# Adding the attention bias on VectorE instead of with an identity matmul

**Trace summary.** How to read it: one execution, slowest core, us unless ns; L and a number is a source line. 1 busy time by engine, 2 the same in 40 slices (tenths; PEclk the granted TensorE clock), 3 DMA queues, 4 the chain that set the end, 5 groups by cost and what they waited for, 6 DMA issues and landing times.

```text
span 3516.9 us, 50112 instructions; the slowest of 8 cores (3510.6 to 3516.9 us)
## 1 busy us (share of the span) xinstructions
PE 3218.5 (92%) x17740; PEld 1539.5 (44%) x17740; DVE 1478.2 (42%) x3181; ACT 855.0 (24%) x1920; POOL 145.6 (4%) x266
## 2 busy tenths in 40 slices
PE   2545699999999999999999989999999999999997
PEld 1433344444444444444444535454444444444443
DVE  5565636656643222312225457657452212222225
ACT  2323314553023001011015125551141010010111
POOL 1000000000000000000000000000000000000000
PEclk9766799999999999999999999999999999999998
DMA  9746154687976544544444952325525443443442
GB/s 205 174 111 163 49 98 92 117 146 154 182 122 118 96 80 79 117 80 100 96 80 125 222 113 43 73 52 140 109 49 96 73 82 73 75 82 72 78 79 96
DMA packets 47903, 368.58 MB, mean 105 GB/s; under 512 B 5296, under 2 KB 5296, under 8 KB 10032
## 3 DMA queue, kind: packets, MB, share of 16 engines
q0 software_dynamic: 37584, 267.67, 42.7%
q1 hardware_dynamic: 10080, 97.72, 8.2%
HBM read 608.89 MB, written 24.12 MB: 180 GB/s over the span
## 4 chain that ended last, share of the span: by engine, by line
PE 83%; DVE 10%; issue 3%; ACT 2%; DMA 1%; DVEq 0%; ACTq 0%; SPq 0%; POOLq 0%
PE pb L847 54%; PE pb L789 12%; PE pb L543 4%; PE pb L833 3%; PE pb L837 2%; DVE Z L1228 1%; PE pb L624 1%; DMA ring<-w_u 1%; DVE xr L1236 1%; PE pb L561 1%; PE pb L748 1%; PE pb L800 1%; DVE tre L1228 1%; DVE P L1228 1%; PE pb L811 1%
## 5 line engine op out<-in xcount | busy, mean ns | idle before, releaser
L847 PE MATMUL pb<-hh,ring 128*128 128x512 bf16 x4096 | 889.3, 379 | 5.9 <-ACT hh L1166 5.9
L847 PE MATMUL pb<-hid,ring 128*128 128x512 bf16 x4096 | 887.3, 379 | 0.0
L847 PEld LDWEIGHTS pb<-hh,ring 128*128 128x128 bf16 x4096 | 400.3, 98 | 492.6 <-issue 13.5
L847 PEld LDWEIGHTS pb<-hid,ring 128*128 128x128 bf16 x4096 | 400.8, 98 | 482.2 <-issue 1.1
L1236 DVE SCALAR_TENSOR_TENSOR xr<-pb,mod,xr 128x512 f32<-128x512 f32 x320 | 240.3, 751 | 730.9 <-PE pb L847 729.2
L1228 DVE TENSOR_TENSOR hid<-rl 128x512 bf16<-128x512 f32 x256 | 177.3, 692 | 696.0 <-ACT rl L1187 695.8
L789 PE MATMUL pb<-h,ring 128*128 128x512 bf16 x2048 | 466.3, 381 | 0.0
L1187 ACT ACTIVATE rl<-pb 128x512 f32<-128x512 f32 x256 | 152.8, 597 | 1180.3 <-PE pb L847 1180.3
L789 PEld LDWEIGHTS pb<-h,ring 128*128 128x128 bf16 x2048 | 200.0, 98 | 242.6 <-issue 5.3
L543 PE MATMUL pb<-h,ring 128*128 128x512 bf16 x896 | 204.7, 390 | 27.9 <-DVE kz L1669 15.0
L847 PE MATMUL pb<-mg,ring 128*128 128x512 bf16 x1024 | 222.8, 379 | 1.1 <-DVE sqm L1236 1.1
(11 more groups left out here) (291 smaller groups left out, 2368.0 us busy)
## 6 DMA issues: line engine op xcount, KB each, us to landing
ring<-w POOLq DMA_DIRECT2D x128, 1024.0 KB, 8.4
ring_a<-w_ada POOLq DMA_DIRECT2D x48, 1024.0 KB, 12.5
xst<-xp SPq DMA_DIRECT2D x8, 2048.0 KB, 15.1
ring<-w_ga POOLq DMA_DIRECT2D x16, 1024.0 KB, 8.6
ring<-w_gs POOLq DMA_DIRECT2D x16, 1024.0 KB, 8.8
xr<-x SPq DMA_DIRECT2D x8, 2048.0 KB, 16.3
ring<-w_o POOLq DMA_DIRECT2D x16, 1024.0 KB, 11.1
xs<-x SPq DMA_DIRECT2D x16, 1024.0 KB, 5.2
```

Source lines behind the costliest of these rows:

```text
L847: mm = t.matmul(pb[b][:], lhsT=ring[i][:, kc, mc * 128:(mc + 1) * 128], rhs=src[:, kc, cols], start=kc == 0, stop=kc == 15)
```

**Timings so far.**

| what | value |
|---|---|
| median of 3 runs | 3519.91 us (3517.09 to 3802.82) |
| the profiled execution | 3518.48 us |
| span of its slowest core | 3516.9 us (all cores 3510.6 to 3516.9) |
| mean granted TensorE clock, that core | 0.963 |
| TensorE busy | 3218.5 us, 92% |
| VectorE busy | 1478.2 us, 42% |
| ScalarE busy | 855.0 us, 24% |
| TensorE's share of the chain that ended last | 83% |
| VectorE's share of it | 10% |

**Computes.**

```python
def _sliding_window_attention(q, k, v, sinks, bias):
    ...
    scores = jnp.einsum('bnqhgd,bnkhd->bnhgqk', q, kk).astype(jnp.float32)
    scores = scores * (HEAD_DIM ** -0.5) + bias
    ...
    scores = jnp.where(valid[None, :, None, None], scores, NEG_INF)
    sink = sinks.astype(jnp.float32).reshape(N_KV_HEADS, GQA_GROUP, 1)
    m = jnp.maximum(jnp.max(scores, axis=-1), sink)
    p = jnp.exp(scores - m[..., None])
    denom = jnp.sum(p, axis=-1) + jnp.exp(sink - m)
    p = (p / denom[..., None]).astype(vv.dtype)
    o = jnp.einsum('bnhgqk,bnkhd->bnqhgd', p, vv)
```

**Change tried.** The identity matmul with the bias is dropped. VectorE adds the bias (bf16, SBUF) to the scores (PSUM) and writes the sum to a new f32 buffer in SBUF; the maxima and the exponentials read that buffer, and the score bank is free again after the add. The order on TensorE and ScalarE is otherwise as it was.

```diff
@@ buffers
+    sx = [lin("sx%d" % i, [128, 2, 256], F32) for i in range(2)]
@@ TensorE
-            t.wait_ge(bm_in.sem, bm_in.at(p))
             for s_ in range(66):
                 if s_ < 64:
...
-                    fill(b, (a_p, (p, s_)))
-                    t.matmul(pb[b][:], lhsT=q[p][:, hp_, nb * 128:(nb + 1) * 128], rhs=kz[:, hp_ // 4, :, nb * 128:nb * 128 + 256],
-                             start=True, stop=False)
-                    mm = t.matmul(pb[b][:], lhsT=identb[:], rhs=biasm[:, hp_, :, :].rearrange("p a b -> p (a b)"), start=False, stop=not first)
+                    fill(b, (d_b, (p, s_)))
+                    mm = t.matmul(pb[b][:], lhsT=q[p][:, hp_, nb * 128:(nb + 1) * 128], rhs=kz[:, hp_ // 4, :, nb * 128:nb * 128 + 256],
+                                  start=True, stop=not first)
@@ ScalarE
-                        ins = a.activation(out=pr[i][:, e2, :], in_=pb[2 + i][:, e2 * 256:(e2 + 1) * 256], func=AF.Exp,
+                        ins = a.activation(out=pr[i][:, e2, :], in_=sx[i][:, e2, :], func=AF.Exp,
@@ VectorE
                     v.wait_ge(mm_s.sem, mm_s.at((p, s_)))
-                    kept(v.reduce_max(out=st[i][:, 6:8], in_=pb[2 + i][:].rearrange("p (e n) -> p e n", e=2), axis=mybir.AxisListType.X))
+                    if s_ == 0:
+                        v.wait_ge(bm_in.sem, bm_in.at(p))
+                    if s_ >= 2:
+                        v.wait_ge(a_p.sem, a_p.at((p, s_ - 2)))
+                    tt(sx[i][:].rearrange("p a b -> p (a b)"), pb[2 + i][:], biasm[:, hp_, :, :].rearrange("p a b -> p (a b)"), A).then_inc(
+                        d_b.sem, d_b.up((p, s_)))
+                    v.wait_ge(d_b.sem, d_b.at((p, s_)))
+                    kept(v.reduce_max(out=st[i][:, 6:8], in_=sx[i][:], axis=mybir.AxisListType.X))
                     after()
```

More of the change, by code:

```diff
@@ L297, in emit @@
     d_k, d_v, d_ut, d_z, d_tree, d_scan, d_rot = (sig(n) for n in ("d_k", "d_v", "d_ut", "d_z", "d_tree", "d_scan", "d_rot"))
-    d_e = sig("d_sink_less_max")
+    d_e, d_b = sig("d_sink_less_max"), sig("d_biased")
     d_s, d_pd, d_o, d_g, d_prev = (sig(n) for n in ("d_score", "d_pdiag", "d_o", "d_gate", "d_prev"))
```

**Predicted.** TensorE was taken to pace both loops before the change, VectorE's serial slot after it. Terms of 24, 18, 13, 2 and 3 us gave +60 us, so 3580 us, range 3556 to 3606.

**After the run.** Run time went up by 1.8%.

The changed kernel takes 3581.07 us (median of 4 runs, 3580.18 to 3582.49) against 3518.52 for the kernel before on the same chip: a ratio of 1.0177, 95% interval 1.0164 to 1.0190, or about 62 us slower. Ratios here are formed from undisturbed runs alone, since in some runs of these kernels one die of the chip was at a lower clock; the times given are medians of all runs, of which a few such runs can lift one by about 1 us.

What follows compares the result with a forecast made beforehand.

Steps and rivals of the forecast that it cites:

- TensorE sets the pace: Both slot loops: a plain slot repeats every 4.33 us on TensorE; VectorE without waits for it needs 4.15, leaving 0.18.
- the add takes 0.69 us: VectorE: an add of PSUM and bf16 takes 0.69 us, and some 0.10 more until the maxima may start.
- The slot of VectorE was to become 4.94 us: Plain slots: VectorE's 4.94 us exceeds TensorE's new 4.11, so the diagonal comes late and the transposes wait every slot.
- 18 for those of pass 0: 40 plain slots of pass 0, already about 4.5 us through modulation work: +0.44 each, 18 us.
- 13 for the GLU slots: 16 GLU slots: VectorE, also waiting for ScalarE, goes from near TensorE's 5.2 us to about 6.1; +0.85 each, 13 us.
- 2 for the state-space slots: State-space slots: TensorE has up to 2 us more work and VectorE fills its waits; +0.15 a pair, 2 us.
- The first term: 40 plain slots of pass 1: +0.61 us each, 24 us.
- the last term: Start and end of both loops: 3 us added.
- At most 28 us were to be removed on TensorE: TensorE: one matmul of 0.22 us less in each of 128 slots, at most 28 us in all.
- The way to a faster kernel: Exponentials or maxima faster from SBUF, slots buffering each other: about 3495 us; chance of over 2% faster 0.02.
- The way to a slower one: TensorE granted a lower clock through gaps of 0.8 us a slot: 3620 us or more; over 2% slower 0.33.

**Why the prediction was right.**

The forecast was 3580 us, range 3556 to 3606; measured 3581.07. A slot is one of the 64 rounds of the attention loop in each of two passes; a plain one holds no piece of the GLU or of the state-space branch. **The main cause**: the add stands in the serial chain of a slot, which runs from VectorE's maxima over ScalarE's exponentials to VectorE's diagonal and gate, and that chain, 4.15 us in the mean, had only 0.18 us of room under TensorE's slot of 4.33. The plain slot of pass 1 went from 4.33 to 5.00, and 60.6 of the 62 us lie in the two loops. With the same add moved one slot ahead, into VectorE's wait for the exponentials and behind the state-space and GLU pieces, the kernel took 3520.15 us, 0.9994 of the kernel before (0.9981 to 1.0007); in the chain it took 3581.07.

Step by step:

- The step that TensorE sets the pace, 4.33 us a plain slot, and that VectorE's own slot without waits for TensorE is 3.87 or 4.44 us, mean 4.15, was borne out: with the matmul dropped and nothing in its place, so without bias and mask, plain slots of pass 1 alternated between 3.86 and 4.42, and the kernel took 3496.1 us.
- The step that the add takes 0.69 us, and 0.10 more until the maxima may start, was right. Measured: 0.685 us on average and 0.80 from the start of the add to the start of the maxima.
- The slot of VectorE was to become 4.94 us, with the transposes on TensorE waiting for the diagonal in every slot. It is 4.71 and 5.29, mean 5.00. The missing 0.06 is mostly the exponentials, two a slot, which take 500 ns from SBUF and took 470 from PSUM; the forecast had left them as they were. With the sum written back into PSUM they took 469 ns and the plain slots 0.06 less. The Trainium skill, in "Perfetto Trace Analysis", section "Optimizing Scalar/DVE Operations", puts ScalarE's access overhead at about 93 ns on SBUF and 51 on PSUM; the trace agrees in sign, with 30 ns of difference. The same section gives VectorE about 60 ns on SBUF and 125 on PSUM; of that the maxima show next to nothing here, 685 ns from SBUF against 687 from PSUM. TensorE does wait, but not only for the diagonal: of the last 35 slots of pass 1, for the diagonal in 18 (5.9 us), for ScalarE's copy of the transposed probabilities in 16 (8.1) and for VectorE's copy of the attention output in 17 (8.4).
- The terms were 24 us for the plain slots of pass 1 (40 at +0.61), 18 for those of pass 0 (+0.44), 13 for the GLU slots, 2 for the state-space slots and 3 for start and end of the loops. Measured: 28.2, 17.8, 5.8 + 7.0 = 12.8, -0.3 + 2.1 = 1.8, and about 1 outside the loops' slots. The first term is 4 too small: 0.06 a slot from the step above makes 2.3 us, the plain slots before were 4.31 in the mean and not 4.33, which makes 1, and four slots were 0.2 to 0.4 us longer than the others, about 1 together; those four are not explained. That the total came within 1 us (the difference within 2.5) is in part luck, as the last term was 2 too large. The GLU slots had been set by VectorE before already (42.5 us in pass 1 with and without the matmul), and not by TensorE as assumed; the 5.2 us assumed for them was near the measured 5.3, so the term came out.
- At most 28 us were to be removed on TensorE. The removal was worth about 25 us where no add followed, and with the add in the chain it was worth about 2 in the loops: the matmul put back and a plain copy on VectorE gave loops of 332.4 and 331.6 us against 331.4 and 330.7.
- The way to a faster kernel was that maxima or exponentials run faster from SBUF: they did not. The way to a slower one was a lower clock from the gaps: the granted clock in the late plain slots was 1.00 before and after, though TensorE was idle in 22 of 175 us.

What the trace alone had left open was whether VectorE's place in the order or its load cost the time. The Trainium skill, in "VectorE: DVE Perf Modes", section "Rules for kernel authors", advises for chained VectorE operations to "Minimize op *count*, not sems". Here the count stayed the same between 3581.07 and 3520.15 us, and only the place of the add differed; in the chain, though, the added operation lengthened VectorE's own slot by its full 0.80 us, as that rule would have it.

One forecast of an experiment failed. The add moved one slot ahead, but in front of the state-space and GLU pieces, was expected at 3513 us and took 3549.55. The plain slots did gain 53 us, but the new place made VectorE wait 2.2 to 2.8 us in the GLU slots of pass 1 (up to 4.4 in pass 0) for the next slot's scores, with the GLU piece behind it for which TensorE then waited 1.6 us. The add put behind those pieces gave 3520.15. There too the GLU slots stayed longer than in the kernel before, 96.8 us over both passes against 86.1, because behind the GLU piece no wait is left; the plain and state-space slots, 13.6 us shorter with one matmul less each, made up for it. So the better place takes away the loss but brings no gain.

**What to carry to other kernels.**

Before work is moved from the busiest engine to a half-idle one, add up that engine's slot in its program order, with the waits for the third engine in it and those for the busiest one left out: here this gave 4.15 against 4.33 us, so 0.8 us of added work cost its full length less 0.18, at a busy share of 59%. The place for such work is a wait in the slot that nothing else fills, one slot ahead; and it should stand behind the instructions that another engine waits for, or its own wait holds those up. Check this for each kind of slot: here the plain slots had such a wait (1.17 us, which fell to 0.45), and the GLU slots had none at a place where the scores were ready, and stayed about 0.66 us longer each than before the change.

**What was not expected of the hardware.**

ScalarE's exponential of 256 f32 columns took 500 ns from SBUF and 470 from PSUM, while VectorE's maxima over 512 columns took 685 and 687: moving the operand out of PSUM helped neither. A VectorE copy of 128x512 f32 from PSUM to SBUF (686 ns) cost as much as the add of the same tile with a bf16 tile (685 ns).
